# A hybrid decoder step on one core: the inverse divided between two engines, and a second down buffer for the experts

### What is the reference?

```
h = RMSNorm(x); proj = h @ w_in                     # 52 column blocks of 256 with w_mem_kv and w_o
o_a = spatial-gating MLP; o_c = attention into 256 memory tokens
o_b = gated delta rule, 8 heads of 128:
      m   = strict_lower(kb @ k^T * decay)          # per chunk of tokens and head
      sol = solve(m + I, [v*beta, kb*exp(G)])       # unit lower triangular
      then a scan over the chunks with state S
x = x + (g_A*o_a + g_B*o_b + g_C*o_c) @ w_o
x = x + MoE(RMSNorm(x)):  32 experts in 4 groups, top 2 of 8 in one group,
      y_e = (silu(t @ gate_e) * (t @ up_e)) @ down_e    # gate, up 1024x512, down 512x1024, fp32
y = RMSNorm(x)
```

### Which lines change?

1. Columns 15 to 30 of the inverse go to DVE (`SOLVE_SPLIT` = 15), in the same `solve` events; `inv_turn` follows the last column there. `solve(15,18)` stands ahead of `conv_s 1` and `solve(18,22)` ahead of `sd_u`. POOL's `zero` moves one gap forward, which on POOL's own list puts it right behind column 14.
2. SP stores `inv`, issues `m_t` of chunk 0 at once, then stores `inv_t`; `t_lo` is loaded behind the store of `inv` alone, `t_up` behind the store of `inv_t` with its own count (`up_loaded`), and PE asks for it only at `tx4`.
3. A second buffer for the first expert's down matrix, `e_down0b`, lies in M. The first expert's down of pair p+1 is loaded right behind the second expert's down of pair p; that of pair 1 right after `xp_turned` is full. The last pair's first down comes in quarters behind its up, the first of them ahead of the wait on `y_mm`.
4. The result goes to `y_out` (region RAW), and SP's wait on `quarter_mm` is one on `oh_mm`, which PE counts between the last gate and up products.

```diff
-    gap(0, ("conv_s", 1), ("solve", 15, 18))
-    gap(1, ("sd_u",), ("solve", 18, 22))
-    gap(2, ("zero",), ("solve", 22, 26), ("turn_v", 0))
-    gap(3, ("solve", 26, 31), ("inv_turn",))
+    gap(0, ("solve", 15, 18), ("conv_s", 1))
+    gap(1, ("zero",), ("solve", 18, 22), ("sd_u",))
+    gap(2, ("solve", 22, 26), ("turn_v", 0))
+    gap(3, ("solve", 26, 31))
...
+                elif e == "solve" and ev[1] >= SOLVE_SPLIT:
+                    for j in range(ev[1], ev[2]):
+                        dve.wait_ge(inv_done, 2 * j)
+                        column_product(tt, j).then_inc(inv_done, 1)
+                        dve.wait_ge(inv_done, 2 * j + 1)
+                        column_out(tt, j).then_inc(inv_done, 1)
+                    if ev[2] == 31:
+                        dve.wait_ge(inv_done, SOLVED)
+                        copy(inv_t[:], inv[:].rearrange("p i k -> p k i")).then_inc(inv_done, 1)
...
                     sp.wait_ge(inv_done, SOLVED)
                     sp.dma_start(inv_rows[0], inv[:]).then_inc(inv_stored, 16)
+                    load_chunk_rows(0)
                     sp.wait_ge(inv_done, SOLVED + 1)
-                    sp.dma_start(inv_rows[1], inv_t[:]).then_inc(inv_stored, 16)
+                    sp.dma_start(inv_rows[1], inv_t[:]).then_inc(turn_stored, 16)
...
-                pe.wait_ge(t_loaded, 128 * (n + 1))
+                pe.wait_ge(t_loaded, 64 * (n + 1))
...
+                pe.wait_ge(up_loaded, up_from + 64 * (n + 1))
                 each(("tx4", n), fn)
...
                 sp.wait_ge(y_mm, 2 * used)
-                sp.dma_start(e_down[0][:], pair("w_down", e, 1)[:, 0]).then_inc(ed_loaded[0], 16)
-                sp.dma_start(e_down[1][:], pair("w_down", e + 1, 1)[:, 0]).then_inc(ed_loaded[1], 16)
+                sp.dma_start(e_down1[:], pair("w_down", e + 1, 1)[:, 0]).then_inc(ed1_loaded, 16)
+                if side is not None:
+                    load_down0(e + 2, side)
...
+                sp.wait_ge(xp_turned, NPART)
+                load_down0(2, 1)
...
-            sp.wait_ge(quarter_mm, rounds)
+            sp.wait_ge(oh_mm, rounds)
```

More of the change, by code:

```diff
@@ L444, in build_step @@
         f_sq = place("f_sq", [TT, D], "RAW")
+        y_out = place("y_out", [128, KD, T], "RAW", D)
         yt = place("yt", [TT, NT, 2, D], "RA", 2 * D)
@@ L696, in load_second @@
                 sp.wait_ge(half_mm, 2)
-                for i in range(2):
-                    sp.dma_start(e_down[i][:, 0:nf], pair("w_down", 2 + i, 1)[:, 0, 0:nf]).then_inc(ed_loaded[i], 16)
+                sp.dma_start(e_down1[:, 0:nf], pair("w_down", 3, 1)[:, 0, 0:nf]).then_inc(ed1_loaded, 16)
                 sp.wait_ge(y_mm, 2)
-                for i in range(2):
-                    sp.dma_start(e_down[i][:, nf:2 * nf], pair("w_down", 2 + i, 1)[:, 0, nf:2 * nf]).then_inc(ed_rest, 16)
+                sp.dma_start(e_down1[:, nf:2 * nf], pair("w_down", 3, 1)[:, 0, nf:2 * nf]).then_inc(ed_rest, 16)
+                load_down0(4, 0)
             def load_inverse(c):
-                sp.wait_ge(t_zero, 2 * c + 1)
-                for i, dst in ((1, t_up[c % 2]), (0, t_lo)):
-                    if i == 0:
+                sp.wait_ge(t_zero, 2 * c + (1 if c else 2))
+                for i, dst in ((1, t_up[c % 2]), (0, t_lo)) if c else ((0, t_lo), (1, t_up[0])):
+                    if c and i == 0:
                         sp.wait_ge(t_zero, 2 * c + 2)
+                    if not c and i == 1:
+                        sp.wait_ge(turn_stored, turn_from + 16)
                     for b in range(4):
@@ L834, in _ @@
             load_second()
-            with sp.Fori(2, NPAIR - 1) as p:
-                load_pair(p * 2, p)
+            with sp.Fori(1, NPAIR // 2 - 1) as p:
+                for j in range(2):
+                    load_pair(p * 4 + 2 * j, p * 2 + j, 1 - j)
+            load_pair(NE - 4, NPAIR - 2, None)
             load_last(NPAIR - 1)
@@ L1142, in own, with experts @@
                            start=(i == 0), stop=(i == 2))
-            def experts(n, first_of=None, last_of=None):
+            def experts(n, side, turn, first_of=None, last_of=None):
+                e_down = (e_down0[side], e_down1)
                 pe.wait_ge(xt_ready, n + 1)
@@ L1194, in experts @@
                         else:
-                            for i in range(2):
-                                pe.wait_ge(ed_loaded[i], (n + 1) * 16)
+                            pe.wait_ge(ed0_loaded[side], ed0_from[side] + (turn + 1) * 16)
+                            pe.wait_ge(ed1_loaded, (n + 1) * 16)
                         for hf in range(2):
@@ L1202, in experts @@
                                 last.then_inc(y_mm, 1)
-                        if f == 0:
-                            last.then_inc(quarter_mm, 1)
                         if f == nf - 1:
@@ L1207, in experts @@
                     return
-                for i in range(2):
-                    pe.wait_ge(ed_loaded[i], (n + 1) * 16)
+                pe.wait_ge(ed0_loaded[side], ed0_from[side] + (turn + 1) * 16)
+                pe.wait_ge(ed1_loaded, (n + 1) * 16)
                 if first_of is None:
-                    pe.wait_ge(ed_rest, ed_rest_in + 32)
+                    pe.wait_ge(ed_rest, ed_rest_in + 16)
                 for fh in range(2):
```

94 lines of the change are left out of this document (55 added, 39 removed).

### What does the profiler show before the change?

The page is one execution under the profiler, slowest core; times in us unless marked ns, Lnnn a source line. Parts: engine busy times, 40 slices in busy tenths (PEclk is TensorE's granted clock), DMA queues, the critical chain, the costliest instruction groups (busy, mean ns, idle before and its releaser), DMA issues.

```text
span 1357.0 us, 23622 instructions
## 1 busy us (share of the span) xinstructions
PE 1266.0 (93%) x10186; PEld 986.7 (73%) x10186; DVE 480.5 (35%) x798; ACT 424.2 (31%) x730; POOL 217.6 (16%) x295
## 2 busy tenths in 40 slices
PE   5999999999999999959999897999999999999996
PEld 4999997888999998859999796544445444444543
DVE  5441353433346656423344776211111111111113
ACT  5532225433243567513456552001001010110004
POOL 0450000000122212830111054010000001000003
PEclk9999999999999999979999997999999999999997
DMA  5234339441262134332113249799999999999987
GB/s 225 94 109 151 117 130 367 157 181 68 89 220 74 63 102 123 114 101 86 55 40 111 105 165 376 315 398 424 430 430 432 431 431 430 430 430 430 431 333 173
DMA packets 68521, 317.91 MB, mean 234 GB/s; under 512 B 30143, under 2 KB 38719, under 8 KB 45521
## 3 DMA queue, kind: packets, MB, share of 16 engines
q1 hardware_dynamic: 66137, 312.80, 59.1%
q0 software_dynamic: 2304, 3.94, 0.8%
HBM read 296.07 MB, written 25.10 MB: 237 GB/s over the span
## 4 chain that ended last, share of the span: by engine, by line
PE 64%; DMA 20%; DVE 5%; ACT 5%; POOL 2%; issue 2%; SPq 1%; POOLq 0%; ACTq 0%; DVEq 0%
PE pp L957 31%; DMA e_up<-in_w_up 17%; PE pp L1134 14%; PE pp L1123 3%; PE pp L1007 2%; DMA yt<-y_rows 1%; PE pp L1333 1%; DVE w_l L2108 1%; PE pp L1353 1%; PE pp L927 1%; POOL inv_s L1968 1%; POOL inv L1973 1%; PE pp L1361 1%; ACT w_h L1537 1%; DMA raw<-in_w_blk 1%
## 5 line engine op out<-in xcount | busy, mean ns | idle before, releaser
L957 PE MATMUL pp<-ht_h,w_h 128*128 128x260 f32 x1248 | 262.1, 291 | 0.6 <-DVE w_l L2108 0.6
L957 PE MATMUL pp<-ht_h,w_l 128*128 128x260 f32 x1248 | 252.3, 284 | 0.0
L957 PE MATMUL pp<-ht_l,w_h 128*128 128x260 f32 x1248 | 252.1, 284 | 0.0
L957 PEld LDWEIGHTS pp<-ht_h,w_h 128*128 128x128 f32 x1248 | 193.4, 190 | 5.0 <-issue 3.6
L957 PEld LDWEIGHTS pp<-ht_l,w_h 128*128 128x128 f32 x1248 | 193.4, 190 | 0.0
L957 PEld LDWEIGHTS pp<-ht_h,w_l 128*128 128x128 f32 x1248 | 193.4, 190 | 0.0
L2108 DVE TENSOR_TENSOR w_l<-raw,w_h 128x2048 fp32r<-128x2048 f32 x52 | 122.3, 2351 | 100.9 <-ACT w_h L1537 100.9
L1134 PE MATMUL pp<-e_up,xt 128*64 128x512 f32 x512 | 114.9, 602 | 16.7 <-DMA e_up<-in_w_up 16.7
L1123 PE MATMUL pp<-sel,h2p 104*128 104x128 bf16 x1920 | 114.7, 222 | 2.6 <-DVE sel L2560 2.6
L1537 ACT ACTIVATE w_h<-raw 128x2048 fp32r<-128x2048 f32 x52 | 99.6, 1916 | 47.4 <-PE pp L957 43.4
L1134 PE MATMUL pp<-e_gate,xt 128*64 128x512 f32 x512 | 112.6, 592 | 1.4 <-DVE xt L2607 1.4
(11 more groups left out here) (443 smaller groups left out, 1699.3 us busy)
## 6 DMA issues: line engine op xcount, KB each, us to landing
e_gate<-in_w_gate SPq DMA_DIRECT2D x15, 4096.0 KB, 20.8
e_down<-in_w_down SPq DMA_DIRECT2D x28, 2048.0 KB, 14.3
e_up<-in_w_up SPq DMA_DIRECT2D x14, 4096.0 KB, 22.6
raw<-in_w_blk SPq DMA_DIRECT2D x52, 1024.0 KB, 5.2
kv_ring<-in_cache_k SPq DMA_DIRECT2D x8, 1024.0 KB, 6.6
kv_ring<-in_cache_v SPq DMA_DIRECT2D x8, 1024.0 KB, 4.8
s_ring<-in_state_gdn SPq DMA_DIRECT2D x16, 512.0 KB, 5.0
e_up<-in_w_up SPq DMA_DIRECT2D x3, 2048.0 KB, 17.8
```

Source lines behind the costliest of these rows:

```text
L957: last = mm(dst, w_[:, k, cs], x_[:, k, ts], start=(k == 0 and q == 0), stop=(k == KD - 1 and q == 2))
```

### How long did it take before?

| what | value |
|---|---|
| median of 3 runs | 1358.15 us (1356.75 to 1359.48) |
| profiled execution | 1358.79 us, its span 1357.0 us |
| mean granted PE clock | 0.978 of full speed |
| busy share of the span | PE 93%, DVE 35%, ACT 31%, POOL 16% |
| chain that ended last | PE 64%, DMA 20% (e_up loads 17%), DVE 5%, ACT 5%, POOL 2% |
| HBM traffic | 296 MB read, 25 MB written |

### What did the forecast say?

PE was taken as busy nearly throughout, leaving its pause before the inverse's merge, the experts' weight stream and the end. -12.5 + 0 - 7.0 = -19.5 us took 1358.79 to 1339.3, median 1338.7, stated as 1339; range 1335.5 to 1343.

### Faster or slower?

Run time went down by 1.6%.

The changed kernel takes 1336.61 us (median of 4 runs, 1335.97 to 1338.31), the kernel before beside it 1358.49 (1356.75 to 1359.48): a ratio of 0.9842, with a 95% interval of 0.9825 to 0.9859. It is faster by 21.9 us; the forecast was 1339. The profiled execution has a span of 1333.8 us, where before it was 1357.0: 23.2 us less. The timelines split that in three.

The account below looks back on a forecast made before the run.

Parts of the forecast that it names:

- The columns on DVE: Inverse: 32 column operations take 12.5 us on DVE, plus 3.1 between them, ending at 581.3 instead of 587.35.
- (c): Inverse: DVE's columns cost 0.79 us each, as beside POOL; `mt4` at 603.5, time 1355 us; chance 0.08.
- (d): Inverse: DVE's columns dearer still; from 0.885 us each they eat the end's gain, at 0.95 time 1360; chance 0.04.
- ACT's list decides, the columns lie 1 us under it: Before the merge: ACT's list slides 6 us and sets `mt4` at 589.0, 10.4 us earlier; columns 1 us under it.
- PE's new wait: Before the merge: PE idles some 4 us ahead of its second `kq`, waiting for ACT's last `turn_v` copies.
- The clock, 2.1 us: Merge of the inverse: of 3 us lost at half clock rate, 2.1 come back.
- The shift lasts until the experts: Behind the inverse PE is busy without a gap for over 100 us, so its 12.5 us gain reaches the experts.
- The second buffer, 0: Experts: `e_up` waits stay, length changes by 0 (-5 to +2); transfers end 4.9 us earlier.
- Rival (a): Experts: the stream shortens as 2 MiB less remain, PE's 16.7 us of waits shrink by up to 4.9; 1334 us; chance 0.12.
- (e): Experts: the early load isn't hidden, or down ahead of gate and up delays `e_up`; +4.9 us once, 1344; chance 0.05.
- The end, -7.0: End: `yt` issued 9.5 us earlier, PE's products then bind, ACT's five pieces end at 1343.3 instead of 1350.35.
- rival (b): End gains nothing: `y_free` comes later, or `yt` beside the down quarters is slowed as much; 1346 us; chance 0.10.

Follow-up runs that it names:

- convolution first: Changed kernel with the sample convolution's second step ahead of DVE's first inverse columns: 1340.33 us, ratio 0.9851.
- without the second buffer: Whole change without its second down buffer (inverse's columns, new transfer order and `oh_mm` wait kept), against the kernel before: 1336.96 us, ratio 0.9835.
- inverse alone: Kernel before with only parts 1 and 2 of the change (columns 15 to 30 on DVE, new transfer order): 1344.63 us, ratio 0.9891.
- both edits: Changed kernel with the sample convolution ahead of DVE's columns, and pairs 4 to 14 loading their first down right behind their up: 1337.13 us, ratio 0.9827.
- once the order was changed: Changed kernel; pair 3 loads no down ahead, pairs 4 to 14 load their first down right behind their up: 1333.16 us, ratio 0.9803.
- the earlier wait alone: Kernel before with only SP's wait on `quarter_mm` made one on `oh_mm`, one down buffer: 1352.05 us, ratio 0.9947.
- columns 11 to 14: Kernel with both edits, and columns 11 to 14 of the inverse on DVE too: 1331.65 us, ratio 0.9789.
- late wait for `yt`: Changed kernel with SP's old wait on `quarter_mm` put back, second down buffer kept: 1343.72 us, ratio 0.9884.

### Why was the prediction right, and which steps were off?

The time was right, 2.4 us too high, and both parts that were forecast to gain did. Between the profiled executions, against which the sum was made, the change gave 22.8 us where the sum had 19.5. All three parts gave more than forecast: 14.2 for 12.5, 0.7 for 0 and 8.2 for 7.0. Point by point:

- **The columns on DVE**: 12.5 us for the 32 and 3.1 for the work between them, the last ending at 581.3; it ended at 580.29 (some 11.8 us for the 32 and 2.7 for the work between). The rate from the router's small operations held, and so did the choice of what happens without POOL's columns beside it (0.42 for 0.85 us, 0.23 for 0.67); POOL had four memsets there, not three. Rivals (c) and (d) are out. That `t_lo` came when I said (587.8) was partly luck, though. The columns ended 1.0 us early, but from there to the landing I had 6.5 us and it took about 7.3: the store of `inv` took 3.1 us until `t_lo` could be issued (2.6 forecast), and the pieces of `t_lo` landed in 2.6 to 3.4 us (1.8 forecast), with `m_t` and the store of `inv_t` under way beside them.
- **ACT's list decides, the columns lie 1 us under it**: nearly so. ACT slid by 5.1 us (569.63 for 564.50, 583.68 for 578.54), not 6, the quarter of a tile behind `s_norm` ran at the full clock, and `mt4` came at 587.64, not 589.0: 11.8 us earlier instead of 10.4, the larger part of what this part gave beyond the forecast. At that point the two chains are level: with the clock up at turn_v, `mt4` waited 1.01 us for `t_lo`.
- **PE's new wait**: I put some 4 us ahead of the second `kq`. It is 3.28 us ahead of turn_v, whose copies stand behind the convolution's silu on ACT. A wrong place with no cost of its own.
- **The clock, 2.1 us**: this term was a little small. From `mt4` to the merge's second product PE needs 4.79 instead of 7.53 us, 2.7 back. (In the earlier trace rows I read the second fall of the clock wrong: a mixture of 0.65 between 598 and 600 puts it near 598.6, not 599.3. No term used it.) With the 11.8 of the start, 14.5, where the sum had 12.5; 14.2 of it reach the experts.
- **The shift lasts until the experts**: right within what the clock adds. From the merge's second product to the first gate product the profiles give 247.5 us (convolution first), 247.7 (without the second buffer), 248.1 (inverse alone), 249.7 (before), 250.0 (changed) and 251.2 (both edits). The three shortest keep the full clock between 612 and 730 us. Before and changed lose it once there, for some 3.4 us, and the run with both edits twice; the windows, before and changed:

```profile
687.00:691.00 4.00, 4.00 (x23) 4.00 (x22) 0.51 (x2) 1.46 (x9) 2.40 (x3) 0.57 0.00 0
```

```profile
694.00:698.00 4.00, 4.00 (x23) 4.00 (x22) 1.20 (x3) 0.59 (x1) 0.00 (x0) 0.57 0.01 4
```

That PE is busy there without a gap for over 100 us was wrong: in each of these profiles it waits 1.4 us some 78 to 80 us behind the merge's second product. Half speed for 3.4 us costs 1.7 us, so most of what parts the short profiles from the others is the clock. Why it falls in some and not in others stays open.

- **The second buffer, 0**: the count in the queue was right in three runs: `e_up` waits 17.3 us against 16.7, no gain over the kernel without it, and -3.8 us of waits once the order was changed. Rival (a) is out, and so is (e): around the start of the experts (840 to 855 us) the transfers are idle for about 3.1 us, where before (850 to 865) it was about 7.4, so most of the early load lies in the hole. Only its size was off: the transfers end some 3 us earlier ahead of the last down's products, not 4.9.
- **The end, -7.0**: measured -8.2. ACT needs 2.78 us a piece, not 2.9, PE's last turns gave 0.7 us more at the higher clock, as I had left open, and ACT starts 3.25 us behind the last rows' products, about as forecast (3.2). But one step of the argument failed without harm: I had `yt` early because the queue runs empty, and the earlier wait alone gains 7.1 us of span with the queue full. Two numbers were off the other way. `yt` was issued 14.5 us ahead of the last rows' products, not 16, because pair 14's rows landed 1.3 us later than before, as one half of rival (b) had it. And `yt` had no 2 us of slack: DVE's addition behind the last piece ends at 1324.69, and ACT takes that piece at 1324.98. Rival (b) is out even so: 24.8 us pass between issue and last landing, about as before (19.4 in the second profile of this kernel), and ACT is ready for each piece only after that.

### What carries over to other kernels?

When a chain's compute and its transfers each end in a wait of the same engine, price them together, clock included: the merge's second product came 7.5 and 3.9 us earlier with one alone and 14.5 with both, because each alone leaves a stall and the lower clock behind it. For a prefetch, count the bytes ahead of each awaited transfer: 2 MiB loaded early shorten no wait while the same 2 MiB stand ahead of every later one, and 3 to 4 us of waits once they don't. Moving work to an engine pays until that engine is full, as DVE was with columns 11 to 14. And test an edit that removes a wait over several runs, since PE may only wait elsewhere, next to work that a lower clock hurts more.

### What did the runs show of the hardware?

The length of a wait alone does not tell whether the clock falls. In the kernel without the second buffer the granted clock fell behind a wait for `e_up` of 1.92 us, and not behind one of 2.22:

```profile
1051.80 8.78 PE L1153 MATMUL pp<-e_up,xt 128*64 128x512 f32 x32 [1.92 <-DMA e_up<-in_w_up]
...
1261.83 7.09 PE L1153 MATMUL pp<-e_up,xt 128*64 128x512 f32 x32 [2.22 <-DMA e_up<-in_w_up]
```

Nor does its place. The changed kernel, run again, and the changed kernel with the late wait for `yt` are the same program until the last pair's downs. In both PE waits 3.1 us ahead of the fifth pair's up products. The clock fell behind this wait in the first and not in the second:

```profile
965.44 8.78 PE L1170 MATMUL pp<-e_up,xt 128*64 128x512 f32 x32 [3.09 <-DMA e_up<-in_w_up]
```

```profile
965.50 7.09 PE L1171 MATMUL pp<-e_up,xt 128*64 128x512 f32 x32 [3.10 <-DMA e_up<-in_w_up]
```

The transpose's copy on DVE took 1.63 us where a memset of POOL began 0.1 us ahead of it, and 1.09 in the changed kernel, where POOL was idle; the store of `inv` was issued beside it in both. The memset in the kernel before:

```profile
587.28 0.95 POOL L1985 MEMSET t_up<- 128x1024 f32 x1
```

The four profiles with all columns on POOL have 1.63, the ten others 1.03 to 1.10. The column operations beside POOL's memsets, between 570 and 573 us, kept their rate (0.41 us at 240 elements). The Trainium skill, page SBUF — State Buffer, section Who interferes with whom, says that a DVE operation with one SBUF input, outside the two-port modes, does not contend with GpSimd. Whether this copy runs in such a mode no row shows. Its 1.09 us for 1024 elements are 1.06 ns each, about what one more element costs a column operation (1.07 ns, from 0.19 us at 31 elements and 0.43 at 256), which speaks for one element at a time; if so, this trace disagrees with the page by 0.5 us. A copy with the memset alone moved was not run.
